# One core's decoder layer: seven products per pair of weight slabs in three quarters of the first FF product, and a third raw weight buffer in the memory stage

### What does this kernel compute?

```
mm = rmsnorm(mem_prompt, norm_mem)            # 256 memory rows
mk, mv = mm @ w_xk, mm @ w_xv
...
x = x + rmsnorm(cross_attention(h, mk, mv, w_xq, w_xo), norm_x_post)
h = rmsnorm(x, norm_ff_pre)
x = x + rmsnorm(jnp.square(jax.nn.relu(h @ w_ff1)) @ w_ff2, norm_ff_post)
```

### What does the change do?

In quarters 1 to 3 the first product takes two slabs at a time as a 2 x 2 block product (two slabs of columns by two halves of 512 of the depth; rows in two halves of 288) with seven block products by Strassen's method in Winograd's form, each of 4 depth tiles times three passes. GpSimd makes the four sums of weight blocks per pair (`comb`), ScalarE and VectorE split the six operands, and VectorE combines the products as it evicts them. The three sums of input blocks are formed once, on VectorE and ScalarE, during the second product of quarter 0. The residual `xT` is stored to DRAM to make room and comes back in the last quarter. In the memory stage weight slabs go through three raw buffers, and two of the row turns come one slab later.

```diff
-        wraw = [at(W0 + s * 4096, f"wraw{s}", [P, KT, P]) for s in range(2)]
+        wraw = [at(W0 + s * 4096, f"wraw{s}", [P, KT, P]) for s in range(2)] + [at(S0 + 32768, "wraw2", [P, KT, P])] + \
+               [at(Z0 + 8 * TT * 4 + s * 4096, f"wraw{3 + s}", [P, KT, P]) for s in range(2)]
...
+        comb = at(Q0 + 8192, "comb", [P, 4, 4 * P])
+        s_at = (X0, X0 + 9216, Z0 + 34816)
+        sumH = [at(o, f"sumH{i}", [P, 4, HT], F32R) for i, o in enumerate(s_at)]
+        sumL = [at(o + 4608, f"sumL{i}", [P, 4, HT], F32R) for i, o in enumerate(s_at)]
+        stmp = at(Z0 + 34816 + 4608, "stmp", [P, 4, HT])
+        p_1 = at(N0 + 9216, "p_1", [P, HT])
+        p_16 = at(N0 + 10368, "p_16", [P, HT])
+        p_165 = at(S0 + 50176, "p_165", [P, HT])
...
+        def raw_slot(t):
+            if t >= T_FF + 16 and (t - T_FF) % 16 < 8:
+                return t % 2 + 3 * ((t - T_FF) % 4 // 2)
+            return (2, 0, 1)[(t - T_XK - 2) % 3] if T_XK + 2 <= t < T_XV + 6 else t % 2
+        def raw_uses(t):
+            return sum(raw_slot(i) == raw_slot(t) for i in range(t + 1))
...
+        PRODUCTS = ("RA0", "T2", "T1", "RA1", "T3", "RB1", "T4")
+        OPERANDS = ("T2", "T1", "RA", "T3", "RB1", "T4")
...
+        def operand_place(p, name):
+            return {"RA": (0, 0, 8), "T1": (1, 0, 4), "T3": (1, 4, 8), "T2": (2, 0, 4), "RB1": (3, 0, 4),
+                    "T4": (3 if p % 2 else 2, 4, 8)}[name]
+        def operand_source(p, name):
+            if name == "RA":
+                return pair_raw(p)[0][:]
+            if name == "RB1":
+                return pair_raw(p)[1][:, 4:8, :]
+            return comb[:, ("T1", "T3", "T2", "T4").index(name), :].rearrange("p (k c) -> p k c", k=4)
+        PAIR_BANK = ((sp_[:, 2, 0:HT], sp_[:, 3, 0:HT], sp_[:, 1, 0:HT], gp[:, 0, 0:HT]),
+                     (sp_[:, 0, 0:HT], gp[:, 1, 0:HT], gp[:, 2, 0:HT], gp[:, 3, 0:HT]))
...
+                        c, i, w = j // 4, j % 4, raw_slot(t0 + j)
+                        if t0 + j == T_XK + 2:
+                            sp.wait_ge(gemm_done, T_XK)
+                        else:
+                            sp.wait_ge(wl_done, slot_free(t0 + j))
+                        sp.dma_start(wraw[w][:].rearrange("p (k a) c -> p k (a c)", k=2),
+                                     w_of[name][:, 2 * i:2 * i + 2, 512 * c:512 * c + 512]).then_inc(w_loaded[w], 16)
                     else:
...
+                    p = j // 2
+                    if p >= 2:
+                        sp.wait_ge(wl_done, operand_at(q, p - 2, "RB1"))
+                        sp.wait_ge(comb_ready, comb_at(q, p - 2, "T4"))
+                    elif p == 0:
+                        sp.wait_ge(wl_done, slot_free(t))
+                    elif q == 1:
+                        sp.wait_ge(x2_stored, 16)
+                        sp.wait_ge(xnr_ready, 10)
+                    else:
+                        sp.wait_ge(wl_done, operand_at(q - 1, 3, "RB1"))
+                        sp.wait_ge(comb_ready, comb_at(q - 1, 3, "T4"))
+                    sp.dma_start(pair_raw(p)[j % 2][:], src).then_inc(w_loaded[raw_slot(t)], 16)
...
+                if q == 0:
+                    sp.wait_ge(x2_ready, 10)
+                    sp.dma_start(x2_away[:], xT[:]).then_inc(x2_stored, 16)
...
+                    if q == QUARTERS - 1 and j == 4:
+                        sp.wait_ge(wl_done, operand_at(q, 3, "T4"))
+                        sp.dma_start(xT[:], x2_away[:]).then_inc(x2_back, 16)
...
+            def combine(q, p):
+                ra, rb = pair_raw(p)
+                t = T_FF + 16 * q + 2 * p
+                def free(name):
+                    if p:
+                        pool.wait_ge(wl_done, operand_at(q, p - 1, name))
+                    elif q > 1:
+                        pool.wait_ge(wl_done, operand_at(q - 1, 3, name))
+                def block(name):
+                    return operand_source(p, name)
+                for e in range(2):
+                    pool.wait_ge(w_loaded[raw_slot(t + e)], 16 * raw_uses(t + e))
+                free("T3")
+                g.tensor_tensor(block("T3"), rb[:, 4:8, :], rb[:, 0:4, :], ALU.subtract).then_inc(comb_ready, 1)
+                free("T2")
+                pool.wait_ge(comb_ready, comb_at(q, p, "T3"))
+                g.tensor_tensor(block("T2"), block("T3"), ra[:, 0:4, :], ALU.add).then_inc(comb_ready, 1)
+                free("T1")
+                g.tensor_tensor(block("T1"), rb[:, 0:4, :], ra[:, 0:4, :], ALU.subtract).then_inc(comb_ready, 1)
+                free("T4")
+                pool.wait_ge(comb_ready, comb_at(q, p, "T2"))
+                g.tensor_tensor(block("T4"), ra[:, 4:8, :], block("T2"), ALU.subtract).then_inc(comb_ready, 1)
+            for q in range(1, QUARTERS):
+                for p in range(4):
+                    combine(q, p)
...
+            def operand_h(q, p, name):
+                if name in ("RA", "RB1"):
+                    t = T_FF + 16 * q + 2 * p + (name == "RB1")
+                    act.wait_ge(w_loaded[raw_slot(t)], 16 * raw_uses(t))
+                else:
+                    act.wait_ge(comb_ready, comb_at(q, p, name))
+                if name == "T4" and p >= 2:
+                    act.wait_ge(gemm_done, product_at(q, p - 2, "T4"))
+                elif name == "T4" and p == 1:
+                    act.wait_ge(gemm_done, g_count(T_FF + 16 * q))
+                elif p:
+                    act.wait_ge(gemm_done, product_at(q, p - 1, "RA1" if name == "RA" else name))
+                else:
+                    act.wait_ge(gemm_done, g_count(T_FF + 16 * q - {"RA": 3, "T1": 2, "T3": 2, "T2": 1, "T4": 1, "RB1": 0}[name]))
+                i, k0, k1 = operand_place(p, name)
+                s_.activation(wH[i][:, k0:k1, :], operand_source(p, name), ACT.Copy).then_inc(wh_done, 1)
+            def pair_square(q, p, e):
+                j = 2 * p + e
+                n = 8 * q + 2 * p + 2 - e
+                act.wait_ge(evac_dve, DVE_BEFORE[T_FF] + n)
+                r = raw[:, e] if e else raw[:, e, HT:TT]
+                seq(s_.activation(r, r, ACT.Relu))
+                act.wait_ge(in_l, IN_FF + n - 2)
+                s_.activation(sq[:, e], raw[:, e], ACT.Square).then_inc(raw_ready, 1)
+                act.wait_ge(raw_ready, N_RAW + n)
+                s_.activation(fH[:, j, 0:TT], sq[:, e], ACT.Copy).then_inc(in_h, 1)
+            def keep_p1(q, p):
+                act.wait_ge(gemm_done, product_at(q, p, "RA0"))
+                if p:
+                    act.wait_ge(evac_dve, DVE_BEFORE[T_FF] + 8 * q + 2 * p - 1)
+                s_.activation(p_1[:], PAIR_BANK[p % 2][0], ACT.Copy).then_inc(p1_ready, 1)
+            def sum_h(i):
+                act.wait_ge(sum_ready, max(i, 2))
+                if i == 1:
+                    act.wait_ge(gemm_done, T_FF + 8)
+                src = (sq, raw, stmp, raw)[i - 1]
+                dst = bH[:, 0:4, HT:TT] if i == 1 else sumH[(0, 1, 0, 2)[i - 1]][:]
+                s_.activation(dst, four(src), ACT.Copy).then_inc(sumh_done, 1)
...
+                for p in range(4 if q else 0):
+                    if p == 0:
+                        operand_h(q, 0, "RB1")
+                        operand_h(q, 0, "T4")
+                    else:
+                        pair_square(q, p - 1, 1)
+                    keep_p1(q, p)
+                    if p:
+                        pair_square(q, p - 1, 0)
+                    if p < 3:
+                        for name in OPERANDS:
+                            operand_h(q, p + 1, name)
+                    else:
+                        for j in range(3):
+                            split_h(T_FF + 16 * q + 8 + j, j)
+                        pair_square(q, 3, 1)
+                        pair_square(q, 3, 0)
...
+            def operand_l(q, p, name):
+                dve.wait_ge(wh_done, operand_at(q, p, name))
+                i, k0, k1 = operand_place(p, name)
+                v.tensor_tensor(wL[i][:, k0:k1, :], operand_source(p, name), wH[i][:, k0:k1, :], ALU.subtract).then_inc(wl_done, 1)
+            def pair_low(q, p, e):
+                j = 2 * p + e
+                dve.wait_ge(in_h, n_in[0] + 8 * q + 2 * p + 2 - e)
+                v.tensor_tensor(fH[:, j, TT:TT + TS], sq[:, e, TP:TT], fH[:, j, TP:TT], ALU.subtract)
+                v.tensor_tensor(fL[:, j, :], sq[:, e, 0:TP], fH[:, j, 0:TP], ALU.subtract).then_inc(in_l, 1)
+            def sum_p16(q, p):
+                dve.wait_ge(p1_ready, 4 * (q - 1) + p + 1)
+                dve.wait_ge(gemm_done, product_at(q, p, "T2"))
+                dve.wait_ge(evac_dve, DVE_BEFORE[T_FF] + 8 * q + 2 * p)
+                seq(v.tensor_tensor(p_16[:], PAIR_BANK[p % 2][1], p_1[:], ALU.add))
+            def sum_p165(q, p):
+                dve.wait_ge(gemm_done, product_at(q, p, "T1"))
+                if 4 * q + p > 4:
+                    dve.wait_ge(mid_ready, 8 * (q - 1) + 2 * p)
```

(228 more changed lines are left out.)

23 lines of the change are left out of this document (10 added, 13 removed).

### What does the profiler show before the change?

How to read it: one execution, slowest core, us unless ns; L and a number is a source line. 1 busy time by engine, 2 the same in 40 slices (tenths; PEclk the granted TensorE clock), 3 DMA queues, 4 the chain that set the end, 5 groups by cost and what they waited for, 6 DMA issues and landing times.

```text
span 1235.1 us, 22092 instructions
## 1 busy us (share of the span) xinstructions
PE 1198.9 (97%) x9518; PEld 1101.0 (89%) x9518; DVE 669.2 (54%) x891; ACT 501.3 (41%) x899; POOL 233.5 (19%) x199
## 2 busy tenths in 40 slices
PE   6999999999998999999989999989999999999997
PEld 5999999999877999998778998789889989989985
DVE  5455998997486544555464443465324334433434
ACT  5454434442377733335454333344213213312421
POOL 1078999993100000000000000000000000000003
PEclk9999999999999999999989999999999999999999
DMA  9232112323100433325256212212322222321322
GB/s 220 74 89 62 53 53 93 104 91 93 61 16 30 158 116 105 98 99 192 82 174 227 94 38 90 81 35 86 103 68 86 86 85 69 101 87 53 96 75 77
DMA packets 134896, 114.31 MB, mean 93 GB/s; under 512 B 7088, under 2 KB 110448, under 8 KB 134736
## 3 DMA queue, kind: packets, MB, share of 16 engines
q1 hardware_dynamic: 131744, 105.55, 28.3%
q10 hardware_dynamic: 3056, 7.36, 1.6%
HBM read 103.26 MB, written 9.76 MB: 92 GB/s over the span
## 4 chain that ended last, share of the span: by engine, by line
PE 90%; ACT 3%; DVE 3%; DMA 2%; issue 1%; POOL 0%; POOLq 0%; DVEq 0%; ACTq 0%
PE gp L1819 34%; PE sp L2116 12%; PE gp L2116 12%; PE gp L2391 9%; PE sp L2391 5%; PE gp L2206 2%; PE sp L1943 2%; PE sp L1920 1%; PE sp L1937 1%; PE sp L2361 1%; PE gp L1835 1%; PE gp L2361 1%; PE gp L1962 1%; PE sp L2233 1%; DMA wraw<-in_w_xv 1%
## 5 line engine op out<-in xcount | busy, mean ns | idle before, releaser
L1240 DVE TENSOR_TENSOR wL<-wraw,wH 128x1024 fp32r<-128x1024 f32 x164 | 208.3, 1273 | 219.6 <-ACT wH L736 217.8
L736 ACT ACTIVATE wH<-wraw 128x1024 fp32r<-128x1024 f32 x164 | 172.8, 1054 | 266.8 <-PE sp L2116 140.0
L1819 PE MATMUL gp<-aH,wH 128*128 128x288 f32 (+2 forms) x928 | 203.4, 301 | 3.3 <-DVE aL L1254 2.5
L1819 PE MATMUL gp<-aH,wL 128*128 128x288 f32 (+2 forms) x928 | 199.9, 297 | 0.0
L1819 PE MATMUL gp<-aL,wH 128*128 128x288 f32 (+2 forms) x928 | 199.7, 297 | 0.0
L712 POOL TENSOR_TENSOR oT<-oT,gff 128x512 f32<-128x512 f32 x4 | 5.4, 1368 | 870.2 <-ACT dump L1198 870.2
L1819 PEld LDWEIGHTS gp<-aH,wH 128*128 128x128 f32 x928 | 151.2, 190 | 7.4 <-issue 5.2
L1819 PEld LDWEIGHTS gp<-aL,wH 128*128 128x128 f32 x928 | 151.5, 190 | 0.0
L1819 PEld LDWEIGHTS gp<-aH,wL 128*128 128x128 f32 x928 | 151.4, 190 | 0.0
L2116 PE MATMUL gp<-wH,fH 128*128 128x512 f32 x208 | 81.6, 392 | 0.0
L2116 PE MATMUL gp<-wL,fH 128*128 128x512 f32 x208 | 81.0, 389 | 0.0
(11 more groups left out here) (417 smaller groups left out, 2410.2 us busy)
## 6 DMA issues: line engine op xcount, KB each, us to landing
wraw<-in_w_ff SPq DMA_DIRECT2D x64, 512.0 KB, 3.9
wraw<-in_w_in SPq DMA_DIRECT2D x36, 512.0 KB, 3.9
gates_scratch<-sq ACTq DMA_DIRECT2D x16, 288.0 KB, 2.3
gate<-gates_scratch SPq DMA_DIRECT2D x16, 288.0 KB, 4.2
wraw<-in_p_att SPq DMA_DIRECT2D x8, 512.0 KB, 4.0
wraw<-in_w_glu SPq DMA_DIRECT2D x8, 512.0 KB, 3.9
wraw<-in_p_ssm SPq DMA_DIRECT2D x8, 512.0 KB, 3.6
wraw<-in_w_out SPq DMA_DIRECT2D x8, 512.0 KB, 3.8
```

What stands on the lines that cost most here:

```text
L736: s_.activation(wH[s][:], wraw[w][:], ACT.Copy).then_inc(wh_done, 1)
L1240: v.tensor_tensor(wL[s][:], wraw[w][:], wH[s][:], ALU.subtract).then_inc(wl_done, 1)
L1819: last = mm(gp[:, b + h, 0:n], w[:, k, :], y[:, k, c0:c0 + n], start=(k == 0 and w is wH[s] and y is xh), stop=(k == KT - 1 and w is wL[s]))
```

### How fast was the old version?

| what | value |
| --- | --- |
| measured time, median of 3 runs | 1237.23 us (1234.17 to 1238.27) |
| profiled execution, its time / its span | 1236.85 us / 1235.1 us |
| granted TensorE clock, mean | 0.99 |
| busy PE / DVE / ACT / POOL | 1198.9 / 669.2 / 501.3 / 233.5 us |
| 625 to 650 us (memory stage): PE busy, granted clock | 21.63 of 25 us, 0.86 |
| 920 to 972 us (first product of quarter 1): PE / DVE / ACT / POOL busy | 52.00 / 20.26 / 17.46 / 0.00 us of 52 |

### Did it help?

Slower: a run takes 0.74% more time than it did.

With the change the kernel took 1244.07 us (1243.05 to 1245.8), the kernel before, timed again beside it, 1235.08 us: ratio 1.0074, 95% interval 1.0054 to 1.0094. The profiled execution took 1243.92 us, its span is 1242.0 us. TensorE was busy 1186.5 us instead of 1198.9 (9,374 matmuls instead of 9,518), VectorE 738.6 instead of 669.2, GpSimd 299.2 instead of 233.5.

The account below looks back on a forecast made before the run. It took TensorE alone to bound the first FF product before the change; with waits, twelve pairs at 12.2 us would gain 7 us and the third raw buffer 4 us, giving 1226 us, range 1213 to 1241.

Parts of the forecast that it names:

- Seven products instead of eight take 19.2 us off TensorE: First FF product, last three quarters: 84 matmuls per pair instead of 96, 19.2 us over twelve pairs if products never wait.
- VectorE's load beside GpSimd makes a pair 12.2 us: Same product: VectorE needs 11.2 us per pair in fixed order, so 12.2 us expected; 0.6 us gained on each of twelve.
- The strongest way to a slower kernel: Same pairs: VectorE's operations stretch beside GpSimd, 1814 ns where 770 is proportional; kernel 1243 us; slower at all given 0.14.
- pair of 13.6 us: Length of a pair of slabs if VectorE's operations stretch beside GpSimd, the case giving 1243 us.
- The third raw buffer gives 4 us: Memory stage: a third raw buffer gives back most of the idle and halved clock behind the load, 4 us.
- The two parts that the prediction itself had read: Memory stage: 3.4 us of idle in the table and 2.5 us of halved clock behind the load.
- Forming the input sums lies under TensorE's work: First quarter: forming the sums of input blocks was to be hidden under TensorE's work; no cost was given.

### Why was the prediction wrong?

It forecast 1226 us, faster with 0.72, and the kernel took 1244.07 us against 1235.08. **The main cause is one place in VectorE's order.** In the last pair of slabs of each quarter, the seventh block product may only start when the fifth one's result has been evicted from its bank. The change put that eviction behind the splits of the first three slabs of the second product, and the third of those waits for a load that can only start when the first split has freed its raw buffer. So TensorE stood for 5.92 us in quarter 1 (5.7 to 5.9 in the others), and the twelve matmuls behind the wait took 3.22 us instead of 1.60. Moving only the third split behind the evictions, all work and loads as they were, gave 1223.86 us, 0.9908 of before (the memory stage's gain, told below, is in both kernels).

Point by point:

- *Seven products instead of eight take 19.2 us off TensorE (12.8 to 11.2 us per pair).* Right as far as TensorE goes. With every such eviction ahead of the splits, a quarter's first product took 45.73 us, where the kernel before needed 51.2 (eight slabs of 6.40 us) and the bare sum is 44.8; the kernel then took 1216.44 us, 0.9846 of before. By the stages of one profile each, the three quarters gave 16.4 of the 19.2 us.
- *VectorE's load beside GpSimd makes a pair 12.2 us, the same for all twelve.* This step failed: it allowed every pair 1.0 us of waiting over the bare 11.2, and the waiting stood elsewhere. The first three pairs of a quarter took 11.76 us each in the change (917.50, 929.26, 941.02, 952.79 us), less than forecast, though some subtractions of 128x512 did stretch to 1055 and 1140 ns. The fourth took 18.7 us (952.79 to 971.48). The prediction multiplied one pair by twelve and never looked at the pair at the quarter's end, where other work, with another wait, stands in the same in-order queue. Three times 11.76 and 18.7 make 54.0 us, 2.8 us more than the 51.2 before: a saving of 6.4 us per quarter had become a loss. Nor did the load set the ordinary pairs: VectorE was busy for 9.2 to 10.7 us in them, not 11.2, and with GpSimd's sums a quarter as wide (VectorE busy 8.2 and 8.5 us) two of them took 11.77 and 11.76 us. What they lost to the bare 11.2 was again order, a wait of 0.36 us for the same eviction behind two splits and 0.24 us to start the matmuls again; with the eviction ahead of the second of these splits, two of the first three pairs of quarter 1 took 11.15 us, the other, with VectorE busy 11.42 us, 11.94.
- *The strongest way to a slower kernel: VectorE stretched by GpSimd, 1243 us.* The number was almost met, for another reason. With the sums on GpSimd a quarter as wide in quarters 2 and 3, three quarters of them left out, VectorE's subtractions fell from 1055 and 1140 to 685 and 784 ns, the wait was still 5.7 us, and the kernel took 1243.12 us: the stretched operations did not set the end of a pair. The Trainium skill, "SBUF — State Buffer", section "Who interferes with whom", says that a VectorE instruction with two inputs in SBUF contends with a GpSimd instruction that reads SBUF; the trace agrees (784 to 1140 ns for the same split). The prediction does not show how its pair of 13.6 us follows from the stretch that it names: 1814 over 770 ns is 2.4, which would make 20.7 us of VectorE's 8.8.
- *The third raw buffer gives 4 us.* Right in kind, undersized: with it alone the memory stage shrank by 6.0 us and the kernel took 1231.04 us instead of 1236.04. The two parts that the prediction itself had read, 3.4 us of idle and 2.5 us of halved clock, were both given back.
- *Forming the input sums lies under TensorE's work.* Nearly: TensorE waited 1.71 us at 890 us, and the stretch up to quarter 1 grew by 1.3 us. The profile names no cause of that wait; VectorE's evictions of the second product ran just then (from 890.48 us), right behind a run of these sums, so the same kind of order is likely, not shown.

That VectorE runs its instructions in program order is what made this a loss: it was idle for 2.99 us with the eviction's inputs ready. The Trainium skill, "PSUM — Partial Sum Buffer", section "Engine vs sequencer instructions", calls the queues of ScalarE, VectorE and GpSimd strict FIFO; this trace agrees, since the eviction at 967.66 us follows the split at 966.52 and not the product that it reads, whose last matmul began at 960.45.

What stays open: by the stages of one profile each, the change's losses of 2.87, 3.24 and 3.42 us in the quarters and 1.3 before them, less 6.0 in the memory stage, leave about +4.8 us, and the medians +9.0. Of the gap, 2.1 us lie in the profiles' first 600 us, which vary by 3.6 us between profiles, and 1.9 us come from the executions that were profiled, 1236.85 us before (median 1235.08) and 1243.92 after (1244.07). Why the first 600 us vary is not known.

### What carries over to other kernels?

Price the last round of a loop by itself: look at what the next stage has put into the same engine's queue, and at the slowest thing that any of it waits for. An eviction that frees a bank for the very next product belongs ahead of every operation that may wait for a load. A saving of 19.2 us of TensorE work was worth nothing until the queue of an engine that was busy only 59% of the span was put in the right order.

### What did the runs show of the hardware?

- A wait of 5.92 us cost more than its length: the granted clock from 968.3 to 971.4 us was 0.50, which is 1.2 GHz of 2.4, and twelve matmuls took 3.22 us instead of 1.60. With the wait cut to 1.70 us, the granted clock behind it was 1.00 (961.1 to 962.9 us).
- Even at the full clock, twelve matmuls behind a short wait took 1.84 us instead of 1.60: 0.24 us more for an interruption of the stream, alike behind waits of 1.70 us and of 0.36 us (the ordinary pairs).
- Beside GpSimd's 128x512 sums of 1291 to 1600 ns in the mean, VectorE's 128x512 subtractions rose from 685 to 1055 and from 784 to 1140 ns in the mean. One by one, in the first products of quarters 1 and 2 of the change, each subtraction that started while a sum ran ended 0.54 to 0.56 us after that sum (1.10 to 1.80 us long); each of the others took 0.68 to 0.69 us.
